# Seventeen early gate/up units for one tile instead of eleven, in a two-layer hybrid encoder

### Which function is being tuned?

```python
def swiglu(h, w_gate, w_up, w_down):
    return (jax.nn.silu(h @ w_gate) * (h @ w_up)) @ w_down

def reference(x, ...):            # x: (8, 2048, 1024) float32
    h = x
    for layer in range(2):
        hn = rms_norm(h, norm_mix_pre[layer])
        # layer 0: gated linear recurrence (512 wide) and short gated convolution (512 wide), causal
        # layer 1: multi-scale causal pooling (512 wide) and spatial gating in blocks of 128 (512 wide)
        m = even_mixer(hn, ...) if layer % 2 == 0 else odd_mixer(hn, ...)
        h = h + rms_norm(m, norm_mix_post[layer])
        f = swiglu(rms_norm(h, norm_ffn_pre[layer]), w_gate[layer], w_up[layer], w_down[layer])  # hidden 2816
        h = h + rms_norm(f, norm_ffn_post[layer])
    return h
```

### What was edited?

The first tile now works 17 units early instead of 11, in 34 slots instead of 22. Eleven of these (6 to 16) keep their weights for the second tile; units 0 to 5 are loaded a second time for it. `A` is laid out as one block for each tile, so that the first tile's 22 chunks fill only the first half of that memory and do not reach the temporaries. What follows runs in the order kept, loaded again, rest: 54 slots instead of 66, with half 1's mixer in the first 42 instead of 50, and its eight output projections from there to 6 slots before the end.

```diff
-EARLY = 11
+EARLY = 17
+KEPT = 11
         first = [(hc, 0) for hc in range(EARLY)]
-        second = [(hc, 1) for hc in range(EARLY)]
+        second = [(hc, 1) for hc in range(EARLY - KEPT, EARLY)]
         rest = [(hc, tile) for hc in range(EARLY, HC) for tile in range(2)]
+        again = [(hc, 1) for hc in range(EARLY - KEPT)]
         self.gated_units = {}
         n = 2 * EARLY
...
         self.room = range(NTMP)
+        self.gated_units = {hc: self.gated_units[hc] for hc, _ in second}
         self.add("constants")
...
-        self.beside((0, 0), second + rest, [(self.run(pieces), len(pieces), 0, 50)], stop=50)
+        self.beside((0, 0), second + again + rest, [(self.run(pieces), len(pieces), 0, 42)], stop=42)
         self.set_gain(PRE_MIX, 1)
-        left = self.beside_outputs((0, 0), second + rest, ("o", 0, 1), ("d", 0, 0), start=50)
+        left = self.beside_outputs((0, 0), second + again + rest, ("o", 0, 1), ("d", 0, 0), start=42)
...
-        A = AMEM[:].rearrange("p (c t) -> p c t", c=HC)
+        A = [AMEM[:, k * HC * NT:(k + 1) * HC * NT].rearrange("p (c t) -> p c t", c=HC) for k in range(2)]
...
-                            ins = e.matmul(ps(it.pair + q), lhsT=A[:, c, blk(it.b)], rhs=W[:, c % 2, q * NT:(q + 1) * NT],
+                            ins = e.matmul(ps(it.pair + q), lhsT=A[it.b // 4][:, c, blk(it.b % 4)], rhs=W[:, c % 2, q * NT:(q + 1) * NT],
...
-                    e.activation(out=A[:, s.hc, toks(s.tile)], in_=ps(s.bank), func=AF.Silu).then_inc(sems["silu"], 1)
+                    e.activation(out=A[s.tile][:, s.hc, :], in_=ps(s.bank), func=AF.Silu).then_inc(sems["silu"], 1)
...
-                    a = A[:, s.hc, toks(s.tile)]
+                    a = A[s.tile][:, s.hc, :]
```

### What did one profiled run look like?

One profiled execution on the slowest core, in us unless ns is written; L12 is line 12 of the kernel. 1 busy time (PEld: TensorE's weight loads), 2 busy tenths in 40 slices (PEclk: granted clock), 3 DMA queues, 4 the chain that ended last, 5 costly groups with the idle time before them and its releaser, 6 DMA issues.

```text
span 1374.5 us, 18823 instructions; the slowest of 8 cores (1367.1 to 1374.5 us)
## 1 busy us (share of the span) xinstructions
PE 1308.4 (95%) x6448; PEld 602.7 (44%) x6448; DVE 598.2 (44%) x842; ACT 512.2 (37%) x766; POOL 217.3 (16%) x492
## 2 busy tenths in 40 slices
PE   2977899999999999999999999999999999999997
PEld 1423444444444444444444444444444444444443
DVE  4777655666564435422354334422354222122122
ACT  3666874777853324222133323222133201111110
POOL 3103211100122113011022113011022002000000
PEclk9999999999999999999999999999999999999999
DMA  8999949653579329934558428935457429953022
GB/s 212 196 170 204 208 137 179 113 94 64 93 224 206 113 95 179 159 66 88 100 155 202 127 108 155 163 66 93 93 156 188 131 107 164 172 101 55 23 100 93
DMA packets 50925, 183.89 MB, mean 134 GB/s; under 512 B 5904, under 2 KB 6032, under 8 KB 50576
## 3 DMA queue, kind: packets, MB, share of 16 engines
q0 software_dynamic: 28368, 102.38, 45.0%
q1 hardware_dynamic: 22320, 80.26, 16.8%
q10 hardware_dynamic: 144, 0.05, 0.0%
HBM read 251.48 MB, written 33.55 MB: 207 GB/s over the span
## 4 chain that ended last, share of the span: by engine, by line
PE 85%; DMA 4%; DVE 4%; issue 3%; ACT 3%; POOL 1%; DVEq 0%; ACTq 0%; POOLq 0%; SPq 0%
PE psum L850 41%; PE psum L915 22%; PE psum L859 10%; PE psum L903 7%; PE psum L883 2%; DMA wring<-w_sc 2%; DMA WORK<-x 2%; PE psum L925 2%; DVE A L1123 0%; ACT A L963 0%; DVE WORK L1088 0%; PE psum L893 0%; DVE WORKB L1098 0%; POOL wring L1272 0%; DVE psum L1083 0%
## 5 line engine op out<-in xcount | busy, mean ns | idle before, releaser
L850 PE MATMUL psum<-XN,wring 128*128 128x512 bf16 x2816 | 636.9, 380 | 4.8 <-DVE A L1104 3.9
L850 PEld LDWEIGHTS psum<-XN,wring 128*128 128x128 bf16 x2816 | 274.0, 98 | 332.2 <-issue 10.2
L915 PE MATMUL psum<-wring,A 128*128 128x512 bf16 x1408 | 307.3, 379 | 0.0
L1104 DVE TENSOR_TENSOR A<-A,psum 128x512 bf16<-128x512 bf16 x176 | 120.1, 685 | 294.5 <-PE psum L850 284.5
L859 PE MATMUL psum<-XN,wring 128*128 128x512 bf16 x896 | 218.7, 392 | 13.2 <-DMA wring<-w_sc 4.8
L963 ACT ACTIVATE A<-psum 128x512 bf16<-128x512 f32 x176 | 105.0, 597 | 318.8 <-PE psum L850 318.4
L915 PEld LDWEIGHTS psum<-wring,A 128*128 128x128 bf16 x1408 | 137.0, 98 | 162.1
L1083 DVE TENSOR_TENSOR psum<-psum,GAIN 128x1024 f32<-128x1024 f32 x64 | 78.9, 1232 | 277.2 <-ACT WORKB L944 277.2
L944 ACT ACTIVATE WORKB<-psum 128x1024 bf16<-128x1024 f32 x64 | 65.5, 1024 | 330.9 <-PE psum L915 253.8
L859 PEld LDWEIGHTS psum<-XN,wring 128*128 128x128 bf16 x896 | 87.7, 100 | 123.0 <-issue 28.3
L903 PE MATMUL psum<-wring,Y 128*128 128x512 bf16 x512 | 116.3, 380 | 8.9 <-DVE Y L1151 7.2
(11 more groups left out here) (116 smaller groups left out, 613.7 us busy)
## 6 DMA issues: line engine op xcount, KB each, us to landing
wring<-w_gu POOLq DMA_DIRECT2D x88, 512.0 KB, 15.2
hbuf<-WORK SPq DMA_DIRECT2D x48, 512.0 KB, 3.4
WORK<-hbuf SPq DMA_DIRECT2D x48, 512.0 KB, 4.3
wring<-w_dn POOLq DMA_DIRECT2D x44, 512.0 KB, 6.2
WORK<-x SPq DMA_DIRECT2D x32, 512.0 KB, 9.4
wring<-w_outs POOLq DMA_DIRECT2D x20, 512.0 KB, 6.7
wring<-w_sc POOLq DMA_DIRECT2D x12, 768.0 KB, 22.5
out<-WORK SPq DMA_DIRECT2D x16, 512.0 KB, 2.9
```

Source lines behind the costliest of these rows:

```text
L850: ins = e.matmul(ps(s.bank), lhsT=W[:, c, s.up * P:(s.up + 1) * P], rhs=XN[s.half][:, c, toks(s.tile)], start=(c == 0), stop=(c == KC - 1))
L915: ins = e.matmul(ps(it.pair + q), lhsT=A[:, c, blk(it.b)], rhs=W[:, c % 2, q * NT:(q + 1) * NT], start=(c == 0), stop=(c == HC - 1))
L1104: e.tensor_tensor(out=a, in0=a, in1=ps(s.bank), op=ALU.mult).then_inc(sems["up"], 1)
```

### What were the times without the change?

| | before |
|---|---|
| time, median of 3 runs (us) | 1378.58 (1378.17 to 1593.28) |
| profiled execution: its own time, its span (us) | 1376.04, 1374.5 |
| TensorE matmuls busy | 1308.4 us, 95% |
| VectorE, ScalarE, GpSimd busy | 44%, 37%, 16% |
| gate/up matmuls (L850) | 2816, 636.9 us busy |
| gate/up unit loads | 88, 512 KB each as written |
| half 0's first gate/up slot begins at | 143.43 us |

### Did it help?

Faster: a run takes 0.71% less time than it did.

The changed kernel takes 1368.64 us (median of 4 runs, 1367.07 to 1368.79), beside 1378.38 us for the kernel before (median of 4, 1376.70 to 1593.28); the ratio is 0.9929, with a 95% interval of 0.9917 to 0.9941. In many executions of the later runs some cores had a granted clock of 0.81 through the first shared stage, which made it 5 to 18 us longer for them, so the stages of those runs are told of the other cores (called undisturbed), and where executions so fall into two groups, 10 to 19 us apart, times are given of the lower group, while ratios and intervals are over both.

The account below looks back on a forecast made before the run. TensorE was taken to bound the kernel almost everywhere, so only its idle time and slow clock could be won back. 5.5 us won less 1.5 us lost gave about 4 us, hence 1374.5 us, range 1369 to 1381 us.

Parts of the forecast that it names:

- 5.5 us won in the first shared stage: Where half 0's last mixer pieces and half 1's norms run beside gate/up slots: 5.5 of 6.4 us would go.
- 1.5 us lost at half 1's output projections: Eight output projections after half 1's mixer get 6 slots in place of 10, adding 1.5 us of waiting for VectorE.
- the spacing of the side work: In the first shared stage, 26 slots instead of 14 for the same side work should remove most of 6.4 us.
- three waits: TensorE in the first shared stage: 1.61 us for a normed block, 2.19 for a transposed block's copy, 0.87 for mixer output.
- a spell at the lower clock: After the second wait in the first shared stage, 24 matmuls take 7.03 us; slow clock counted at about 1.7 us.
- 6.4 us: Waits and slow clock of TensorE in the first shared stage together; most should go, counted as 5.5 us.
- The squeeze of half 1's mixer: 50 slots to 42 takes 14 us of cover; ScalarE and VectorE shares rise about a tenth, neither becomes the limit.
- the wait of 1.54 us: At half 1's output projections, an existing TensorE wait put down to VectorE; 1.5 us more was added for closer projections.
- The eight such waits, 12 us: Strongest way to end slower: half 1's eight output projections each wait 1.54 us, 12 us against 5.5 won, so 1385 us.
- The repeated loads: Six gate/up units loaded again should stay hidden, as the transfers are busy only 73% and 54% of the time.

Follow-up runs that it names:

- the second trace: The changed kernel, unaltered, timed again beside the kernel before; ratio interval 0.9912 to 1.0021, three lower-group executions at 1365.76 to 1366.81 us.

### Why the size was wrong and the direction right

The forecast was a sum of two terms: 5.5 us won in the first shared stage, less 1.5 us lost at half 1's output projections. They measured 7.5 us and none to 0.6 us. Both failed in size, and the loss in its cause too.

**The main cause is the spacing of the side work in the first shared stage.** It was named in the prediction and it held. With 26 gate/up slots in place of 14 for the last mixer pieces and half 1's norms, that stage became 7.5 us shorter for the same work (75.1 to 67.6 us). With the same 26 slots but the side work packed into the first 14 it went back to 77.3 us, and the whole to 1375.2 to 1378.1 us, the level of the kernel before beside it (1374.3 to 1377.0 us; the change took 1365.8 to 1366.8 us there). With 20 slots it took 71.7 us, about half of the gain. The new layout of the activations and the second loads of six units, tried without the added slots, gave no gain and made the stage 1.6 us longer.

**How the spacing acts.** TensorE takes its steps in a fixed order, and a transpose in that order waits for a norm on VectorE and a copy on ScalarE. In the 40 us from 150 us on, ScalarE was busy 35.47 us before (first line) and 31.12 us after (second line), while TensorE went from 35.91 to 39.74 us (stretch, length, busy us of TensorE, its weight loads, VectorE, ScalarE and GpSimd, granted clock, DMA share, GB/s):

```profile
150.00:190.00 40.00, 35.91 (x205) 17.41 (x202) 22.87 (x30) 35.47 (x46) 9.53 (x19) 0.96 0.69 168
```

```profile
150.00:190.00 40.00, 39.74 (x224) 19.82 (x228) 23.33 (x30) 31.12 (x42) 10.36 (x23) 1.00 1.04 216
```

At 89% busy ScalarE ran behind TensorE's order; at 78% it runs ahead. Its waits in the whole stage show the reversal, for the activation that follows a gate matmul: 0.7 us before (first line), and 5.4 us in five waits after (second line; engine, line, releaser: us in total, times, longest). Now ScalarE waits for TensorE. That ScalarE's load alone sets the pace isn't shown: with the side work packed again it was busy 34.09 us of these 40 on one core, less than before, and TensorE only 34.69 us. A normed block also passes through GpSimd and VectorE before its transpose.

```profile
ACT A L963 <- PE psum L850: 0.7, 1, 0.7
```

```profile
ACT A L966 <- PE psum L853: 5.4, 5, 1.8
```

Part of ScalarE's load is changing tables: the groups of its instructions in that stage before count 11 table loads of 1283 ns, 14.1 of its 57.4 us, five of them ahead of the activation of a gate slot. This is the group of those five:

```profile
L963 ACT ACT_TABLE_LOAD x5 | 6.4, 1283 | 1.2 <-PE psum L850 1.1
```

The Trainium skill, page "ScalarE: Activation LUTs", section "What ACT_TABLE_LOAD costs", gives about 1283 ns for one; the trace agrees.

**The win of 5.5 us was too small: it measured 7.5 us.** The prediction added three waits and a spell at the lower clock on one core to 6.4 us and took off 0.9 us that would stay. On that core the stage fell from 74.9 us to the 67.6 us that all cores then took, by 7.3 us: nothing of the 6.4 us stayed. The other 0.9 us stand in no wait that the timeline lists, except for 0.16 us by which a later wait of 1.10 us became 0.94. The mean of the cores is above that, since two of them had taken longer before (75.5 and 76.1 us).

**The lower clock was no loss of its own.** It had been counted at 1.7 us beside the waits. Another core of the kernel before had no such spell: granted clock 1.00 in the stage, and 24 matmuls in 5.34 us after the same wait of 2.19 us. Its stage still took 75.5 us, since a later wait for the recurrence's output was 2.01 us there, where the core with the slow spell had 0.87 us. In the kernel with half 1 alone squeezed, whose first shared stage is that of before, four cores without the spell took 74.8 to 75.7 us and two with it 75.1 and 75.7 us. The timeline of the core without the spell, in the kernel before (start us, us, work, idle before and its releaser):

```profile
167.92 0.61 PE L925 MATMUL psum<-IDENT,WORKB 128*128 128x128 bf16 x8 [2.19 <-ACT XN L958]
168.36 5.34 PE L850 MATMUL psum<-XN,wring 128*128 128x512 bf16 x24
...
188.12 4.04 PE L903 MATMUL psum<-wring,Y 128*128 128x512 bf16 x18 [2.01 <-DVE Y L1151]
```

So the side work's own pace set the end of the stage, and slow matmuls only filled time that would have been waited. As an account of that one core the sum of 6.4 us holds; but the 1.7 us in it were the side work's pace and not a price of the clock, since at full clock TensorE waits that time instead.

**The squeeze of half 1's mixer costs next to nothing,** as predicted, but not for the reason given. From 50 slots to 42, its stretch stayed at 159 us for the same work. ScalarE's share was to rise by about a tenth; it went from 71% (113.13 of 158.90 us) to 72% (104.03 of 145.10 us), since with fewer gate slots it had five gate activations and four table loads fewer to do there. On two of eight cores TensorE waited 0.8 and 0.2 us for a weight of the mixer, on the others for nothing.

**The loss of 1.5 us at the closer output projections was wrong in size and in cause.** It measured 0.6 us in the first trace of the change, where two of eight cores had a lower granted clock in that stretch, and none in the second trace (57.4 against 57.5 us). The prediction took the wait of 1.54 us there for one on VectorE, and made it longer because the projections stand closer. In the trace VectorE itself waits at that place for a transfer: its addition for the first projection needs a block of the input `x`. That load is issued only when the mixer's last product has freed its buffer, 167.5 us after the loader (SyncE) came to it (first line; second line: the two loads, 3 us after the first projection has begun; third line: the addition, 4.14 us idle until the load landed):

```profile
SPq L84 <- DVE Y L1151: 167.5, 1, 167.5
380.48 1.07 SPq L1293 DMA_DIRECT2D WORK<-x  x2
388.00 1.28 DVE L1088 SCALAR_TENSOR_TENSOR WORK<-psum,STAT,WORK 128x1024 f32<-128x1024 f32 x1 [4.14 <-DMA WORK<-x]
```

With the projections just as close but the mixer over 12 slots earlier, the same loads were issued 16.7 us ahead of the first projection, at 381.98 us:

```profile
365.26 1.48 SPq L1293 DMA_DIRECT2D WORK<-x  x2
```

There the wait was gone, and the stretch took 48.85 us, 1.75 us less than the kernel before for the same slots. The spacing has a part in it: the third projection comes a slot (1.7 us) sooner after the first in the changed kernel, and its wait rose from 0.8 us in the mean of eight cores (none to 2.1 us) to 1.8 us in the first trace and 1.5 us in the second. A wait of 0.7 us at a later gate slot, on every core before, went in exchange. The eight such waits, 12 us, that the prediction named as the way to end slower did not come: only this one projection waits.

**The repeated loads stay hidden,** as predicted: the two short waits for a mixer weight in half 1's mixer can't be put down to them, as two cores of the kernel with half 1 alone squeezed, which loads nothing twice, waited 0.7 and 0.5 us for the same weight. In the first shared stage the loads can cost. With the layout and the second loads but the slots of before, ScalarE waited 0.6 to 2.4 us there for half 1's input, and the stage was 1.6 us longer; in the changed kernel ScalarE has no such wait.

**What stays open.** The first shared stage gives 7.5 us, and the times differ by 9.7 us, and by about 10 us when taken again. In the mean of the cores the traces stand 6.5 us apart the first time (1370.4 and 1363.9 us) and 8.1 us the second (1362.3 us on the six cores at a granted clock of 0.99). In the executions of the second timing with all eight cores at that clock, the mean of the cores is 1370.6 us before (eight executions) and 1361.9 us after (three), 8.7 us less, and the slowest core 1374.2 and 1364.6 us, 9.6 us less. So some 1 us of the gain in time is that the slowest core stands less far above the mean, 2.7 us instead of 3.5, and some 1 us of the mean lies outside the first shared stage; no run shows what either comes from. On the slowest cores, 1364.2 us in the second trace is 10.3 us below the slowest before: 2.2 us of that lie ahead of the first gate/up slot (143.4 to 141.2 us), 7.3 us in the first shared stage, 0.75 us at the projections. Ahead of that slot, until about 127 us, the two kernels issue the same loads in the same order. The latest core reached it at 140.8 us to 143.4 us in the traces of kernels with this same beginning, so scatter can explain the 2 us; it isn't shown that it does.

### What carries over to other kernels?

When one engine is nearly full on average, look for the stretch in which its helpers are denser than elsewhere, and move its own independent work there: 12 slots moved there from two later stretches gained 7.5 us, at the price of six repeated loads, in a stretch whose transfers were busy 70% of the time. Test such a gain by keeping the slots and packing the side work again, which separates the spacing from everything that came with it. Before a wait and a slow clock are added as two losses, compare a core that has only one of them. And follow a wait one step further: the engine that it is put down to can itself be waiting for a transfer, as at the third output projection, and then an earlier load removes it.

### What did the runs show of the hardware that was not expected?

The lower granted clock after a wait is not the same on every core of one execution. In the kernel before, after the same wait of 2.19 us, 24 matmuls took 7.03 us on one core and 5.34 us on another. After a wait of 1.96 us the changed kernel with its side work packed again ran 8 matmuls in 3.47 us, 434 ns each at a granted clock of 0.52 and so at the lower of the two levels (1.2 GHz), against 1.89 us at 2.4 GHz. The Trainium skill, page "TensorE: Matmul & The Clock Gate", section "What's actually happening", says that the gated clock is the default and that activity releases it; the rows agree as far as a fall after a wait goes.
